# Scaling and shifting x for the uncorrected pairs: from VectorE to GpSimd

## What was changed

`late_rows` moves from VectorE's program to GpSimd's: the same two operations on the same five pieces of `xr`, with the same semaphores. GpSimd waits for the rows of the statistics (`rows_ready`) and then does all five pieces in one go, where VectorE did one piece at the end of each of the pairs 0 to 4. VectorE's calls are taken out.

```diff
@@ gpsimd
+            def late_rows(l):
+
+                pool.wait_ge(rows_ready, 2 * l + 1)
+                for s, (lo, hi) in enumerate(LATE):
+                    pool.tensor_tensor(xr[:, lo:hi, :], xr[:, lo:hi, :], over_tiles(rstd, hi - lo), ALU.mult
+                                       ).then_inc(late_scaled, 1)
+                    pool.wait_ge(late_scaled, NLATE * l + s + 1)
+                    pool.tensor_tensor(xr[:, lo:hi, :], xr[:, lo:hi, :], over_tiles(shift, hi - lo), ALU.add
+                                       ).then_inc(late_shifted, 1)
+
+            late_rows(0)
...
+            late_rows(1)
@@ vector
-            def late_rows(l, s):
-
-                lo, hi = LATE[s]
-                dve.tensor_tensor(xr[:, lo:hi, :], xr[:, lo:hi, :], over_tiles(rstd, hi - lo), ALU.mult
-                                  ).then_inc(late_scaled, 1)
-                dve.wait_ge(late_scaled, NLATE * l + s + 1)
-                dve.tensor_tensor(xr[:, lo:hi, :], xr[:, lo:hi, :], over_tiles(shift, hi - lo), ALU.add
-                                  ).then_inc(late_shifted, 1)
...
                         for i in range(DEFERRED):
                             body(i, False, early=(i == 0), fixed=True)
-                            if i < NLATE:
-                                late_rows(l, i)
```

## The program it belongs to

```python
x = layer_norm(DN_ALPHA * x + mix, ln_mix_g[l], ln_mix_b[l])
f, st = conv_ffn(x, ffn_prev[l], f_w_up[l], f_w_dw[l], f_b_dw[l], f_w_down[l])
x = layer_norm(DN_ALPHA * x + f, ln_ffn_g[l], ln_ffn_b[l])

def conv_ffn(x, prev, w_up, w_dw, b_dw, w_down):
    g, v = jnp.split(x @ w_up, 2, axis=-1)
    g, new_prev = causal_dwconv(g, prev, w_dw, b_dw)
    return (jax.nn.gelu(g, approximate=False) * v) @ w_down, new_prev
```

## Baseline

| What | Value |
|---|---|
| Profiled execution: its own time; its span | 2642.71 us; 2640.9 us |
| Busy: TensorE, VectorE, ScalarE, GpSimd | 97%, 60%, 45%, 7% |
| Granted TensorE clock, mean | 0.992 |
| Chain that ended last: TensorE, VectorE, issue, ScalarE | 82%, 9%, 5%, 2% |
| 440 to 454 us (uncorrected pairs, first layer) | TensorE busy 14.00 us with 96 matmuls, VectorE 11.38 us |
| Split of a 128x1024 weight chunk, L1197, 424 to 540 us | 1.220 us median |
| ScalarE's first late affine, L815 | starts at 444.4 us |
| GpSimd's additions, L358, 128x320 | 165, mean 1031 ns |

### One profiled run, no edit

One profiled execution on the slowest core, in us unless ns is written; L12 is line 12 of the kernel. 1 busy time (PEld: TensorE's weight loads), 2 busy tenths in 40 slices (PEclk: granted clock), 3 DMA queues, 4 the chain that ended last, 5 costly groups with the idle time before them and its releaser, 6 DMA issues.

```text
span 2640.9 us, 48654 instructions
## 1 busy us (share of the span) xinstructions
PE 2570.7 (97%) x17334; PEld 2525.8 (96%) x17334; DVE 1580.9 (60%) x2458; ACT 1187.8 (45%) x2031; POOL 177.6 (7%) x180
## 2 busy tenths in 40 slices
PE   8999799999999999999999999999999999999996
PEld 7999699999999999999998879999999999999996
DVE  7999867744533344455567876885444334454555
ACT  6887645534332343343335554554343233433333
POOL 3777000000000000000000000000000000000000
PEclk9999899999999999999999999999999999999998
DMA  8444243444454344445452224444445434444542
GB/s 278 142 138 135 87 154 132 140 156 146 158 167 144 128 151 147 152 157 167 151 169 98 96 72 135 160 142 144 151 150 175 149 121 151 150 144 157 174 143 80
DMA packets 119823, 382.57 MB, mean 145 GB/s; under 512 B 30000, under 2 KB 30384, under 8 KB 119600
## 3 DMA queue, kind: packets, MB, share of 16 engines
q1 hardware_dynamic: 99936, 373.27, 42.0%
q0 software_dynamic: 1136, 6.25, 0.8%
q10 hardware_dynamic: 18688, 2.21, 0.6%
HBM read 375.39 MB, written 8.27 MB: 145 GB/s over the span
## 4 chain that ended last, share of the span: by engine, by line
PE 82%; DVE 9%; issue 5%; ACT 2%; DVEq 1%; POOL 0%; DMA 0%; ACTq 0%; SPq 0%; POOLq 0%
PE acc L412 26%; PE acc L414 26%; PE acc L413 26%; DVE w_lo L1197 2%; DVE sc L1388 2%; ACT w_hi L761 1%; POOL prods L358 0%; PE acc L438 0%; PE acc L439 0%; PE acc L440 0%; DVEq L1387 0%; PE sc L602 0%; DVE u_pad L1365 0%; PE sc L603 0%; DMA w_raw<-in_w_in 0%
## 5 line engine op out<-in xcount | busy, mean ns | idle before, releaser
L412 PE MATMUL acc<-xh,w_hi 128*128 128x320 f32 (+1 forms) x3648 | 1132.6, 310 | 10.1 <-DVE w_lo L1197 5.5
L414 PE MATMUL acc<-xh,w_lo 128*128 128x320 f32 (+1 forms) x3648 | 1130.6, 310 | 0.0
L413 PE MATMUL acc<-xl,w_hi 128*128 128x320 f32 (+1 forms) x3648 | 1125.9, 309 | 0.0
L1197 DVE TENSOR_TENSOR w_lo<-w_raw,w_hi 128x1024 fp32r<-128x1024 f32 (+2 forms) x680 | 835.4, 1268 | 158.7 <-ACT w_hi L761 158.6
L761 ACT CAST w_hi<-w_raw 128x1024 fp32r<-128x1024 f32 (+2 forms) x680 | 703.4, 1072 | 503.5 <-PE acc L414 486.8
L412 PEld LDWEIGHTS acc<-xh,w_hi 128*128 128x128 f32 x3648 | 686.0, 188 | 26.1 <-issue 11.7
L414 PEld LDWEIGHTS acc<-xh,w_lo 128*128 128x128 f32 x3648 | 687.8, 189 | 0.0
L413 PEld LDWEIGHTS acc<-xl,w_hi 128*128 128x128 f32 x3648 | 685.7, 188 | 0.6
L412 PE MATMUL acc<-h_split,w_hi 128*128 128x320 f32 x1408 | 435.3, 309 | 0.0
L413 PE MATMUL acc<-h_split,w_hi 128*128 128x320 f32 x1408 | 434.4, 309 | 0.0
L414 PE MATMUL acc<-h_split,w_lo 128*128 128x320 f32 x1408 | 434.4, 308 | 0.0
(11 more groups left out here) (217 smaller groups left out, 1788.4 us busy)
## 6 DMA issues: line engine op xcount, KB each, us to landing
w_raw<-in_up SPq DMA_DIRECT2D x352, 512.0 KB, 4.1
w_raw<-in_down SPq DMA_DIRECT2D x128, 704.0 KB, 4.8
w_raw<-in_w_in SPq DMA_DIRECT2D x64, 512.0 KB, 5.5
w_raw<-in_w_out SPq DMA_DIRECT2D x32, 512.0 KB, 4.3
w_raw<-in_w_q SPq DMA_DIRECT2D x32, 512.0 KB, 4.3
w_raw<-in_w_o SPq DMA_DIRECT2D x64, 256.0 KB, 2.8
w_raw<-in_w_kv SPq DMA_DIRECT2D x8, 512.0 KB, 4.4
out_y<-xr SPq DMA_DIRECT2D x4, 640.0 KB, 2.9
```

Source lines behind the costliest of these rows:

```text
L412: pe.matmul(out, wh, hi[:, k, 0:width], start=first, stop=False)
L413: pe.matmul(out, wh, lo[:, k, 0:width], start=False, stop=False)
L414: mm = pe.matmul(out, wl, hi[:, k, 0:width], start=False, stop=last)
L1197: dve.tensor_tensor(w_lo[:, slot, 0:n], w_raw[:, slot, 0:n], w_hi[:, slot, 0:n], ALU.subtract).then_inc(lo_ready, 1)
```

## Measured

Run time went up by 0.79%.

The kernel became slower: 2662.96 us median (2661.13 to 2663.20) against 2641.86 us (4 runs of each), a ratio of 1.0079 with a 95% interval of 1.0067 to 1.0092. That is 21.1 us, outside the forecast range and on the other side.

The account below looks back on a forecast made before the run. TensorE, busy 97% of the span, was taken to bound the kernel. Gains of 2.1 us (weights) and 0.4 us (x) made 2.5 us per layer, 5.0 us in all: 2637.0 us, range 2634.0 to 2641.5.

Parts of the forecast that it names:

- The relief: First up projection: VectorE loses two operations, 2.3 us of each of five pairs; TensorE gains 5.0 us in all.
- the waits for weights: TensorE's waits for VectorE's low halves of weights, seven uncorrected pairs per layer: 2.1 us, expected to vanish.
- the 1.5 us wait for x: TensorE's wait for the last low half of x, behind pair 6's chain: mostly stays, only 0.4 us gained.
- That GpSimd would be in time: GpSimd starts before the first pair ends and stays ahead of ScalarE, whose first affine begins at 444.4 us.
- the forecast of 28 to 33 us: GpSimd's 32 tiles of operations per layer: 28 us at 0.88 us each, 33 us at the mean of 1.03 us.
- the size of the slow-down beside GpSimd: VectorE's split 1.43 against 1.22 us; on roughly 9 us of work 1.6 us per pair, less than 2.3 us removed.
- The other side: Contention at its worst throughout, 1.56 times: TensorE loses some 3 us more per layer, 2648 us; chance of slower 0.07.

## Review

### Why the prediction was wrong

The main cause: while GpSimd's ten operations ran in one burst (416.7 to 445.0 us in the first layer), nine of the ten VectorE instructions with two SBUF inputs had to wait until a GpSimd instruction (2.2 to 3.9 us long) had ended, and GpSimd's in turn waited for VectorE's. The nine lost 16.6 us within pair 0 and the start of pair 1. TensorE then waited 10.1 us in the first layer instead of 3.6, and at the lower clock behind the two stalls lost some 4 us more: 10.6 us in the first layer and 11.2 us in the second. With fills that read nothing in place of the operations, GpSimd as busy and from the same point on, the kernel took 2635.32 us, against 2662.96 with the operations and 2642.08 before: GpSimd's reading costs the time.

The relief was right in its mechanism and a little small. The prediction had VectorE's 2.3 us per pair go, the waits for weights vanish and 1.1 of the 1.5 us wait for x stay, worth 5.0 us over both layers. With the operations left out on both engines the kernel took 2635.40 us, 6.7 us less than before, and TensorE's waits fell from 3.6 to 0.8 us per layer, 5.6 us in all.

That GpSimd would be in time was right: the burst ended at 445.0 us, 9 us before ScalarE's first affine began at 454.35 us. That its 28.3 us match the forecast of 28 to 33 us is in part luck. Spread out, one piece behind each pair, the same ten operations took 24.7 us; in the burst some of them lasted 3.1 to 3.9 us because they had waited behind VectorE.

The step that failed is the size of the slow-down beside GpSimd. The prediction took the split's 1.43 us in the convolution, where GpSimd computes too, against 1.22 us as a rate (1.17 times on 9 us of VectorE work, 1.6 us per pair), found it less than the 2.3 us removed, and put it at nothing in the sum. But it is a wait for an instruction to end, and GpSimd's instructions in the convolution are one tile long (0.88 us), while the new ones are three or four. In the burst VectorE's ten instructions with two SBUF inputs took 24.1 us in place of 7.55 us, 3.2 times. The two signs of a wait stood in the row it cited: the split's minimum of 1.208 us is undisturbed, and its maximum of 1.906 us lies 0.7 us above that, less than one GpSimd instruction. Here the split reached 3.28 us.

The other side was named with the right engine and too small a price: 1.56 times throughout gave 2648 us, at a chance of 0.07 for any slowing. By its figures VectorE loses 12 us per layer and TensorE 3; measured were 16.6 and 10.6 us in the first layer. It scaled a ratio again, kept the slow-down even over all of VectorE's work, and had no term for TensorE's clock, which was granted at 0.62 and 0.67 in the 8 us stretches in which TensorE went on behind the two stalls.

Length and placement of GpSimd's instructions decide how much is lost, with the same arithmetic throughout. With GpSimd's operations cut into single tiles, still in one burst, the kernel took 2642.36 us, as much as before: the split lasted at most 1.92 us, and VectorE's delay was 9.6 us. With the long instructions kept but one piece started behind each of the pairs 0 to 4 it took 2638.79 us, ratio 0.9985 (0.9975 to 0.9994), and VectorE's delay was 5.7 us in the first layer, 0.4 to 2.8 us per pair, the most at the last piece, before which VectorE had no idle time left.

The Trainium skill states the rule, in "SBUF — State Buffer", sections "Who interferes with whom" and "Summary: rules for kernel authors": a VectorE instruction with two SBUF inputs contends with a GpSimd instruction that reads SBUF, not with one that only writes it, and the later one is blocked until the first is done. The runs agree: 1.84 us for an instruction of 0.28 us beside products and sums, 0.28 us beside fills. By that rule one could have listed which of VectorE's operations in a pair can wait, and for how long at most; how much of it reaches TensorE depends on placement, as the runs show.

### What to carry to other kernels

Before work goes from VectorE to GpSimd, list VectorE's instructions in the same stretch that read two tensors from SBUF: each may wait for a GpSimd instruction to end, so the price is up to the length of GpSimd's instruction for each, not a percentage. Keep GpSimd's instructions short, or start them where VectorE is idle or reads PSUM (the banks). Read a slow-down beside another engine from minimum and maximum, not from the median: a minimum at the undisturbed length and a fixed excess mean a wait, which grows with the other engine's instructions.

### What the runs showed of the hardware

- The two engines took turns: during GpSimd's ten instructions ran ten VectorE instructions with two SBUF inputs, and the nine that were held up end 0.1 to 1.1 us after a GpSimd instruction did, the 0.28 us ones too. Where a split came first (434.64 us), it kept its 1.22 us and GpSimd's instruction took 3.23 us.
- An operand that is one value per partition did not count as a second SBUF input: a step of the gate's convolution (L1534 of the kernel after) reads the bank, such values of `params` and the SBUF tensor `work`, and kept its 0.47 us while GpSimd computed.
- GpSimd filled 128x960 in 0.90 us; a product of that size took at least 2.2 us.
- TensorE's clock: behind idle times of 4.09 and 5.24 us the matmuls ran 0.27 us apart instead of 0.15, and with the work in single tiles, where its longest wait was 1.3 us, the granted clock stayed at 1.00.
